# The state-space tables made during the input projection, and a recurrence step shared between DVE and POOL

## The edit

A new helper makes the transition values on DVE and, in eight lots of eight groups, the products of `fs` and `cs` on POOL, during the input projection, from parameters that now come laid out as the engines need them. The two lots ahead of the rotation and the six behind it are stored to memory outside the core. The input ring has three slots instead of four. When the experts of layer 0 are nearly through, both tables are loaded into ring slots that have come free. The S5 layer is one stage: TensorE turns the loaded `fs` into its own place, copies are spread over ACT and DVE and the sort over three engines. In each recurrence step POOL makes the two products with the imaginary part and DVE the other product and the sums. The four state outputs leave behind the Gelu, and the last two blocks of the gated unit's weights are asked for before the S5 layer ends.

```diff
+class S5Weights:
...
+        self.t0, self.t1, self.fs = (mix[:, i, 512:MIX_W] for i in range(3))
+        self.raw = [spare[:, 512 * b:512 * (b + 1)].rearrange("p (k c g) -> p k c g", k=4, c=C5) for b in range(2)]
...
+    def load(self, sp):
+
+        sp.dma_start(self.lam[:], self.k.i["s5_lam"]).then_inc(self.loaded, 16)
+
+    def scalar(self, act):
+
+        S, v = self.k.nc.scalar, self.values()
+        act.wait_ge(self.a_ok, 1)
+        S.activation(v["sn"], v["a2"], ACT.Sin).then_inc(self.e2, 1)
+        S.activation(v["sh"], v["a2"], ACT.Sin, scale=0.5).then_inc(self.e2, 1)
+
...
+        dve.wait_ge(self.loaded, 16)
+        exp("dt", lam[:, 2])
+        do("x", "lr", "dt", ALU.mult)
+        do("ang", "li", "dt", ALU.mult)
...
+            own.inc(tt(f[0], ar[:, j], cor, ALU.mult))
+            own.do(tt(f[1], ai[:, j], coi, ALU.mult))
+            own.do(tt(wr[:, j], f[0], f[1], ALU.subtract))
+            own.inc(tt(f[0], ar[:, j], coi, ALU.mult))
+            own.do(tt(f[1], ai[:, j], cor, ALU.mult))
+            own.do(tt(wi[:, j], f[0], f[1], ALU.add))
+        own.inc(V.tensor_copy(self.a8[:, 0], ar[:, CH]))
+        own.do(V.tensor_copy(self.a8[:, 1], ai[:, CH]))
+        own.inc(V.tensor_scalar(wi[lo], wi[lo], -1.0, None, ALU.mult))
+        own.inc(V.tensor_scalar(ar[hi], ar[hi], -1.0, None, ALU.mult))
+        own.do(V.tensor_scalar(ai[:], ai[:], -1.0, None, ALU.mult))
+        dve.sem_inc(self.ready, 1)
+
+    def raw_load(self, pool, n):
+
+        pool.dma_start(self.raw[n % 2].rearrange("p k c g -> p (k c g)"), self.k.i["s5_bc"][:, n]).then_inc(self.raw_in[n % 2], 16)
+
+    def lot(self, pool, n):
+
+        G, own, raw = self.k.nc.gpsimd, self.own, self.raw[n % 2]
+        g = slice(GL * n, GL * (n + 1))
+        t0, t1 = (t.rearrange("p (s c g) -> p s c g", s=CH, c=C5) for t in (self.t0, self.t1))
+
+        def base(i):
+            return raw[:, i].unsqueeze(1).broadcast_to([P, CH, C5, GL])
+
+        def power(a, first):
+            return a[:, first:first + CH, g].unsqueeze(2).broadcast_to([P, CH, C5, GL])
+
+        pool.wait_ge(self.raw_in[n % 2], 16 * (n // 2 + 1))
+        own.inc(G.tensor_tensor(t0, base(0), power(self.wr, 0), ALU.mult))
+        own.do(G.tensor_tensor(t1, base(1), power(self.wi, 0), ALU.mult))
+        if n:
+            pool.wait_ge(self.fs_out, 16 * n)
+        own.do(G.tensor_tensor(self.fs.rearrange("p (g s c) -> p s c g", g=GL, s=CH), t0, t1, ALU.add))
+        pool.dma_start(self.k.d["s5_fs"][:, n * 1024:(n + 1) * 1024], self.fs).then_inc(self.fs_out, 16)
+        own.inc(G.tensor_tensor(t0, base(2), power(self.ar, 1), ALU.mult))
+        own.do(G.tensor_tensor(t1, base(3), power(self.ai, 1), ALU.mult))
+        if n:
+            pool.wait_ge(self.cs_out, 16 * n)
+        own.inc(G.tensor_tensor(self.cs[:, :, 0, :].rearrange("p g c -> p c g"), raw[:, 2],
+                                self.ar[:, 0, g].unsqueeze(1).broadcast_to([P, C5, GL]), ALU.mult))
+        own.do(G.tensor_tensor(self.cs[:, :, 1:, :].rearrange("p g s c -> p s c g"), t0, t1, ALU.add))
+        if n + 2 < LOTS5:
+            self.raw_load(pool, n + 2)
+        pool.dma_start(self.k.d["s5_cs"][:, n * 1152:(n + 1) * 1152], self.cs[:].rearrange("p g s c -> p (g s c)")).then_inc(self.cs_out, 16)
+
+    def gpsimd_first(self, pool):
+
+        self.own = Own(pool, self.own_p)
+        for n in range(2):
+            self.raw_load(pool, n)
+        pool.wait_ge(self.ready, 1)
+        pool.dma_start(self.k.d["s5_a8"], self.a8[:].rearrange("p a g -> p (a g)")).then_inc(self.a8_out, 16)
+        for n in range(2):
+            self.lot(pool, n)
+
+    def gpsimd_rest(self, pool):
+
+        for n in range(2, LOTS5):
+            self.lot(pool, n)
+        pool.wait_ge(self.a8_out, 16)
+        pool.wait_ge(self.fs_out, 16 * LOTS5)
+        pool.wait_ge(self.cs_out, 16 * LOTS5)
...
-    NB, SLOTS_IN = 384, 4
+    NB, SLOTS_IN = 384, 3
...
                 for n in range(SLOTS_IN, BLOCKS):
-                    sp.wait_ge(done[2], n // 2 - 1)
+                    sp.wait_ge(done[2], (n - SLOTS_IN) // 2 + 1)
                     sp.dma_start(wr[:, n % SLOTS_IN], w[:, :, n * NB:(n + 1) * NB]).then_inc(w_ready[n % SLOTS_IN], 16)
...
+                weights.gpsimd_first(pool)
...
                     pool.sem_inc(S["roped"], 1)
+                weights.gpsimd_rest(pool)
...
+                    if n == 0:
+                        weights.scalar(act)
...
+                weights.vector(dve)
                 dve.wait_ge(tables, 48)
...
+                if after:
+                    after(sp, y_done)
...
-def s5_layer(k, zT, gain, rows, glu, room):
...
-def s5_prepare_phase(k, s, loaded, raws, s0_loaded, stored):
...
-def s5_scan_phase(k, s, zT, glu):
...
+def s5_phase(k, place, arena, tables_in, zT, gain, rows, glu):
...
+        FS_DVE = (5, 7, 9, 11, 13, 15)
+        SORTS = {"act": (0, 1, 2), "dve": (3, 4), "pool": (5, 6, 7)}
...
-        def power(eng, own, out, base, j, buf, g):
-
-            n = g.stop - g.start
-            t = [prod[:, buf + i, :, g] for i in range(2)]
-            for i, a in enumerate((s["ar"], s["ai"])):
-                own.inc(eng.tensor_tensor(t[i], base[:, i, :, g], a[:, j, g].unsqueeze(1).broadcast_to([P, C5, n]), ALU.mult))
-            own.sync()
-            own.do(eng.tensor_tensor(out[:, g].rearrange("p g c -> p c g"), t[0], t[1], ALU.add))
-
-        def powers(eng, own, buf, tokens, steps, fs_sem, cs_sem):
-            for quarter in range(4):
-                for i in tokens:
-                    power(eng, own, fs[:, :, i, :], s["pb"], CH - 1 - i, buf, slice(quarter * G5 // 4, (quarter + 1) * G5 // 4))
-                eng.sem_inc(fs_sem, 1)
-            for j in steps:
-                power(eng, own, s["cs"][:, :, j, :], s["pc"], j, buf, slice(0, G5))
-            eng.sem_inc(cs_sem, 1)
+        def sort(copy, i):
+            copy(xg.rearrange("q (g s c) -> q g s c", s=CH, c=C5)[:, :, CH - 1 - i, :],
+                 xc[:, i * D:(i + 1) * D].rearrange("q (g c) -> q g c", c=C5)).then_inc(q["sorted"], 1)
+
...
+                for t in range(TILES):
+                    sp.wait_ge(q["normed"], t + 1)
+                    sp.dma_start(rows[t], xn[0:ROWS[t], t, :]).then_inc(q["stored"], 16)
+                sp.wait_ge(q["stored"], 16 * TILES)
+                sp.dma_start(xc, k.d["xn"].rearrange("(q s) d -> q (s d)", s=CH)).then_inc(q["chunks"], 16)
+                sp.wait_ge(q["own_ps"], KC)
                 for n in range(2):
                     load_glu(k, glu, sp, n)
+                sp.wait_ge(q["cross"], 16)
+                sp.wait_ge(q["fin_ok"], 1)
+                for n in range(2, 4):
+                    load_glu(k, glu, sp, n)
...
+                pool.wait_ge(q["chunks"], 16)
+                for i in SORTS["pool"]:
+                    sort(G.tensor_copy, i)
+                pool.wait_ge(q["sorted"], CH)
+                own.do(G.memset(pad, 0.0))
+                pool.wait_ge(q["b0_ok"], 1)
...
+                k.clear_within(pool)
+                def skip(t):
+                    pool.wait_ge(q["kk_ok"], 2 * t + 2)
+                    G.tensor_tensor(kk[:, t, 0, :], kk[:, t, 0, :], dd[:, t], ALU.add).then_inc(q["skip"], 1)
+
+                for n in range(PCH):
+                    pool.wait_ge(q["step"], n + 1)
+                    G.tensor_tensor(t1[:, 0], x[:, n, 1], a8[:, 1], ALU.mult).then_inc(q["turn"], 1)
+                    G.tensor_tensor(t1[:, 1], x[:, n, 0], nai, ALU.mult).then_inc(q["turn"], 1)
+                    if n >= 4 and (n - 4) % 3 == 0 and (n - 4) // 3 < KC:
+                        skip((n - 4) // 3)
...
+                pe.wait_ge(tables_in, 32)
+                pe.wait_ge(q["b0_ok"], 1)
+                for m in range(16):
                     if m >= 2:
-                        pe.wait_ge(copied, m - 1)
+                        fs_there(pe, m - 2)
                     for i in range(4):
                         g = 4 * m + i
-                        last = nc.tensor.transpose(ps[:, m % 2, i * P:(i + 1) * P], s["fs"][:, g * P:(g + 1) * P], k.ident[:])
-                    last.then_inc(turned, 1)
+                        last = nc.tensor.transpose(ps[:, m % 2, i * P:(i + 1) * P], fs[:, g * P:(g + 1) * P], k.ident[:])
+                    last.then_inc(q["turned"], 1)
...
+                pe.wait_ge(q["sorted"], CH)
+                fs_there(pe, 15)
...
+                    both_there(pe, "u_copied", min(m // 2 + 1, 7))
                     for i in range(4):
                         g = 4 * m + i
-
-
                         for h in range(2):
                             last = nc.tensor.matmul(ps[64 * h:64 * h + 64, 2 + g // 12, (g % 12) * NCH:(g % 12 + 1) * NCH],
-                                                    turned_fs[:, m % 4, i * P + 64 * h:i * P + 64 * h + 64], s["u"][:, g, :],
-                                                    start=True, stop=True)
-                    last.then_inc(contrib, 1)
```

(167 more changed lines are left out.)

519 lines of the change are left out of this document (212 added, 307 removed).

## What the kernel has to compute

```python
def _s5_mixer(u, s0_re, s0_im, lam_re, lam_im, log_dt, b_re, b_im, c_re, c_im, d_skip, w_glu, b_glu):
    ...
    dt = jnp.exp(log_dt.astype(f32))[:, None]
    mag = jnp.exp(lr * dt)
    ang = li * dt
    ab_re = mag * jnp.cos(ang)
    ab_im = mag * jnp.sin(ang)
    ...
    bb_re = co_re[..., None] * br - co_im[..., None] * bi
    bb_im = co_re[..., None] * bi + co_im[..., None] * br
    ...
    A_re, A_im, X_re, X_im = lax.associative_scan(_complex_affine_combine, (a_re, a_im, bu_re, bu_im), axis=1)
    ...
    y = (jnp.einsum('gcp,ntgp->ntgc', c_re.astype(f32), x_re)
         - jnp.einsum('gcp,ntgp->ntgc', c_im.astype(f32), x_im)).reshape(n, t, D_MODEL)
    y = y + d_skip.astype(f32) * uf
    zg = jax.nn.gelu(y)
    hg = zg @ w_glu.astype(f32) + b_glu.astype(f32)
    out = hg[..., :D_MODEL] * jax.nn.sigmoid(hg[..., D_MODEL:])
```

## The kernel as it stood

| what | value |
|---|---|
| profiled execution | 1628.54 us, span 1626.3 us |
| busy, share of the span | PE 77%, DVE 35%, ACT 14%, POOL 5% |
| PE busy, 20 to 180 us (input projection) | all of it |
| DVE busy in the input projection | 1.11 us of 20 to 40, 1.67 of 40 to 60, 5.75 of 60 to 100, 11.69 of 100 to 140, 21.91 of 140 to 180 |
| POOL busy, 60 to 100 us (rotation) and 100 to 180 us | 7.65 us, nothing |
| S5 layer, start of its norm to start of the gated unit | about 841.6 to 1040 us |
| PE, DVE, POOL busy of 900 to 920 | 7.10, 19.51, 18.84 us |
| granted TensorE clock, 840 to 920 | 0.50 |
| DMA share, 820 to 840 | 0.13 |
| `ring<-in_moe_w`, issue to landing | 39.0 us, 2048 KB each, x151 |

### Profiler output for the unedited kernel

The page is one execution under the profiler, slowest core; times in us unless marked ns, Lnnn a source line. Parts: engine busy times, 40 slices in busy tenths (PEclk is TensorE's granted clock), DMA queues, the critical chain, the costliest instruction groups (busy, mean ns, idle before and its releaser), DMA issues. The chain is left out here.

```text
span 1626.3 us, 26390 instructions
## 1 busy us (share of the span) xinstructions
PE 1254.6 (77%) x11391; PEld 733.0 (45%) x11391; DVE 576.6 (35%) x1362; ACT 234.6 (14%) x488; POOL 78.5 (5%) x96
## 2 busy tenths in 40 slices
PE   7999887978887877867656347996888776886764
PEld 4555673335544434434325236643644443543431
DVE  1024556042332322321238999125233232132122
ACT  1010212010111001001024123302011100010001
POOL 0100102000000000000002900000000000000000
PEclk9999878986999879888875578897699998698886
DMA  7422352953999999999942002482399999999993
GB/s 241 155 78 78 116 183 91 383 224 154 425 425 425 427 426 426 426 426 424 428 147 60 1 1 86 171 366 103 142 427 426 425 427 424 427 425 426 426 427 146
DMA packets 70142, 465.21 MB, mean 286 GB/s; under 512 B 14940, under 2 KB 32604, under 8 KB 44764
## 3 DMA queue, kind: packets, MB, share of 16 engines
q1 hardware_dynamic: 67572, 461.57, 69.7%
q10 hardware_dynamic: 2448, 1.87, 0.4%
HBM read 456.70 MB, written 6.72 MB: 285 GB/s over the span
## 5 line engine op out<-in xcount | busy, mean ns | idle before, releaser
L1499 PE MATMUL gu<-ring,xgT_e 128*32 128x256 f32 x3456 | 247.9, 441 | 92.6 <-DMA ring<-in_moe_w 91.0
L1499 PEld LDWEIGHTS gu<-ring,xgT_e 128*32 128x32 f32 x3456 | 123.6, 125 | 210.4 <-issue 81.6
L1523 PE MATMUL xps<-pick_e,token_rows 128*128 128x128 f32 (+1 forms) x768 | 156.0, 339 | 5.3 <-DVEq L1711 5.3
L1786 DVE TENSOR_TENSOR hid_e<-gu,act_g_e 64x256 f32<-64x256 f32 x64 | 38.3, 598 | 321.0 <-ACT act_g_e L1683 319.7
L1523 PEld LDWEIGHTS xps<-pick_e,token_rows 128*128 128x128 f32 (+1 forms) x768 | 119.0, 212 | 45.6 <-issue 16.1
L1515 PE MATMUL yps<-ring,hidT_e 128*32 128x256 f32 x1376 | 106.4, 461 | 31.8 <-DVE hidT_e L1792 21.6
L465 PE MATMUL z_ps<-win_ring,xT 128*128 128x384 f32 x384 | 127.5, 488 | 0.8 <-PEq L235 0.8
L465 PEld LDWEIGHTS z_ps<-win_ring,xT 128*128 128x128 f32 x384 | 71.6, 190 | 49.3 <-issue 2.7
L1796 DVE COPY token_rows<-yps 32x256 f32<-32x256 f32 x64 | 26.6, 415 | 171.4 <-PE yps L1515 171.4
L1507 PE MATMUL hps<-ident,hid_e 32*64 32x32 f32 x1024 | 44.3, 227 | 45.7 <-DVE hid_e L1786 45.7
L1515 PEld LDWEIGHTS yps<-ring,hidT_e 128*32 128x32 f32 x1376 | 49.1, 126 | 66.7 <-DVE hidT_e L1792 36.4
(11 more groups left out here) (399 smaller groups left out, 1494.9 us busy)
## 6 DMA issues: line engine op xcount, KB each, us to landing
ring<-in_moe_w SPq DMA_DIRECT2D x151, 2048.0 KB, 39.0
wg_first<-in_moe_w SPq DMA_DIRECT2D x21, 2048.0 KB, 36.9
wg_rest<-in_moe_w SPq DMA_DIRECT2D x20, 2048.0 KB, 40.2
win_ring<-in_w_in_even SPq DMA_DIRECT2D x12, 1536.0 KB, 10.7
ring<-in_w_out_even SPq DMA_DIRECT2D x4, 1536.0 KB, 11.5
wg_first<-in_s_w_glu SPq DMA_DIRECT2D x2, 2048.0 KB, 10.3
wg_rest<-in_s_w_glu SPq DMA_DIRECT2D x2, 2048.0 KB, 14.3
kv<-in_cache_k SPq DMA_DIRECT2D x8, 256.0 KB, 3.4
```

The costliest lines, as they stand in the source:

```text
L1499: last = nc.tensor.matmul(out[STRIP[q], 0:WIDE], x[:, c, :], units[half][:, at:at + WIDE], start=c == 0, stop=c == KC - 1)
L1523: last = nc.tensor.matmul(xps[:].rearrange("p a b -> p (a b)")[:, c * n:(c + 1) * n], xn[0:r, t, c * P:(c + 1) * P], rows_of[0:r, t, 0:n], ...
L1786: V.tensor_tensor(by_turn(hid[HI, :]), columns(gu[b % 2][HI, 0:WIDE]), columns(act_g[HI, :]), ALU.mult).then_inc(hidden, 1)
```

## A guess before measuring

The prediction took the layer to be bound by a chain on one engine at a time, not by transfers. It summed 1629.9 - 67 + 5 + 5 + 7 = 1580 us, with 1558 to 1600 holding it 8 times in 10.

## Timing with the edit

The kernel now needs 3.0% less time.

The changed kernel takes 1579.64 us (median of 4 runs, 1577.06 to 1583.49) against 1629.05 us: a ratio of 0.9699, 95% interval 0.9675 to 0.9724, so 49 us less. The profiled execution of it took 1577.91 us, with a span of 1576.1 us against 1626.3.

A forecast was written before the change was run, and what follows sets the result against it.

The forecast's parts named there:

- The stretch ahead of the recurrence: S5 layer, norm to recurrence: table making leaves the path, sort at 874, contributions at 902, recurrence at 907; 67 us less.
- an idle time before the layer: Before the S5 layer: the two tables, 9 MB, are reloaded in the nearly idle 820 to 840 us.
- The recurrence: S5 recurrence: two POOL products, two handoffs and the last DVE sum make a step about 1.4 us, not 1.25; 5 us more.
- The outputs: End of the S5 layer: the state outputs now leave after the Gelu; about 5 us more.
- The input projection: Input projection: POOL makes eight lots of 15 to 17 us, ending near 180 to 195; 7 us more.
- late rotation and slower DVE operations: Input projection: TensorE is busy throughout, so both cost directly; 7 us together.
- POOL and DVE holding each other up: Projection and recurrence: 24 us lots add 55 us, 1.9 us steps add 20; kernel near 1640 us; chance of slower 0.04.

## Review

### Why the forecast was right, and where two of its terms were not

**The main cause.** The kernel is 49 us faster because the two tables are no longer multiplied out between the S5 layer's norm and its recurrence. With only those products and sums taken out of the kernel before (constant fills in their place), the recurrence began 82.9 us after the layer's start instead of 132.6, and the whole took 1581.4 us against 1630.0. That is 49.7 us of path. The changed kernel begins its recurrence 57.9 us after the start, 74.7 us less, and gives a third of it back elsewhere.

**The stretch ahead of the recurrence: 67 us forecast, 74.7 measured.** The forecast had the right mechanism, the table making gone from the path, but the course it gave for what stays there is off at each step, and the errors partly cancel. It placed the sort 32 us after the layer's start, behind the 16 groups of table turns. That was the wrong limit: the turns were over after 18 us, and the sort began after 25.6 us, when the chunks of tokens landed, 12 us from their request. From the sort to the first contributions it gave 28 us, and they took 11.1; from there to the recurrence it gave 5 us, and they took 21.3. It also had the tables loaded in an idle time before the layer; the last one landed 3 us after the layer's start, which the late chunks hid. Of the 74.7, 49.7 is the table making, shown by the kernel before without it. The other 25 is the rest of the restaged layer. No run isolates its parts; the traces show that the parameter turns and the copies behind them are gone, that the table is turned while the chunks are on their way and not in turn with the contributions, and that ACT and DVE share the copies. Only 2.7 us of the 25 lie ahead of the sort, which began 28.3 us after the start before.

**The recurrence: 5 us longer forecast, 3.6 measured.** Right, and for the forecast's reason, two POOL products and two hand-overs in each step. A shared step is 1.37 us against 1.25; the forecast had 1.4. POOL's two products take 0.42 and 0.49 us, more than the 0.37 that it reckoned for each, and DVE waits 0.29 us for the second of them in nearly every step, so POOL sets the step. With both products back on DVE the 32 steps took 39.9 us instead of 43.7. In the whole time, 1578.3 against 1579.6 us, this is not resolved.

**The outputs: 5 us forecast, 5.5 measured.** Right. The state outputs are requested behind the Gelu, the last of them at 989.0, and the stage waits until they have landed, 3.1 us later: from the last of the 16 output copies to the next stage 14.0 us against 9.5.

**The input projection: 7 us forecast, 18.3 measured.** This is the term that was mis-sized. The forecast reckoned POOL's own time, and that was right: a lot takes 17 us, the rotation starts at 78 and the last store is asked for at 188.6. It named late rotation and slower DVE operations, and gave them 7 us together without working out a stall. What it did not put into the sum is that DVE's operations with two inputs in core memory stand still while POOL multiplies. It had POOL and DVE holding each other up only as the way in which it could fail, with POOL's lots stretched from 17 to 24 us; in fact POOL hardly slowed, and DVE paid. A subtraction took 5.30 us instead of 0.69, an operation of the retention rotation 5.42 instead of 0.42, and TensorE, which had waited for nothing between 60 and 187 us, waited 11.7 us and ran slower behind each wait. With the arithmetic of six of the eight lots left out, and all their transfers kept, DVE's durations were those of before, the projection ended 10 us earlier and the kernel took 1567.2 us; of the 8 us that were left, 4 belong to the late rotation and 4 to a wait for weights that only this variant had. The late rotation's 4 us are in the changed kernel too: TensorE waited 1.9 us, and with the slow block behind this wait it had fallen back by 3.8. Starting the rotation one lot earlier took this away and gained nothing (1580.5 us): POOL's lots then ended 11 us later and held up more of DVE's last work, so that TensorE was through 5.5 us earlier but waited 8.9 us for DVE, and the projection ended 1.8 us later.

**What made the total agree.** The forecast said -67 + 5 + 5 + 7 = -50 us. The traces say -74.7 + 3.6 + 5.5 + 18.3, less 0.2 between the projection and the S5 layer, which is -47.5, and -2.7 behind it. The -2.7 has no known cause: in the six profiled kernels that part lasts 583.5 to 589.8 us without an order in it. So the direction and the main term were reasoned rightly, but that the total was met this closely is luck: two errors, 8 us and 11 us, cancelled.

### What to carry to other kernels

Work moved under a busy stage was not free here, because the engine that took it held up another engine on the stage's own chain: look for operations of DVE with two inputs in core memory that TensorE waits for before giving POOL long back-to-back operations there. Size what stays of a stretch by what ends each wait there, here first a 12 us load and not TensorE. And a step-by-step recurrence gained nothing from a second engine that needed 0.42 + 0.49 us for two products which the first did in 0.22 us each, on the step's own chain.

### What the runs showed of the hardware

- Queued POOL products shut out DVE's two-input operations, at little cost to POOL. A DVE operation on two inputs in core memory that was recorded as starting 0.09 us before a POOL product ended only after that product and the next (4.7 us in all), and then lengthened the third POOL operation by 0.34 us. The same happened at 155.09 us (5.42 instead of 0.42, over products of 2.36 and 2.35 us) and, with one lot ahead of the rotation, at 183.17 (5.22). DVE operations with one input, or with one of two inputs in the accumulation memory, kept their durations beside POOL (a reduction 0.69 us, the scaling of the attention output 0.42). The Trainium skill, "SBUF — State Buffer", section "Who interferes with whom", says that a DVE instruction with two SBUF inputs (SBUF is the core memory) contends with a GpSimd instruction that reads SBUF. The trace agrees on which operations collide. The same page of the Trainium skill, section "SBUF: two separate sides", says that whichever of the two starts first gets the shared pair for the whole instruction, and the other fully blocks. In the trace the hold went over two queued POOL instructions, 4.7 us, with DVE's operation recorded first; which of them was in fact issued first, the record does not show.
- A stall costs TensorE more than its length. Behind each of its waits of 1.9 us or more in the projection, the next block of 16 matmuls was slow: 7.02, 6.56 and 6.71 us behind waits of 1.9, 2.7 and 7.1; 7.12 behind 2.2 with the late lots empty; 7.61 behind 7.0 with one lot ahead of the rotation; 5.33 to 5.43 elsewhere. In the 20 us with the wait of 7.1 the granted clock was 0.83, and 1.00 in the same 20 us before, so part of it ran at 1.2 GHz.
- A small POOL operation has no fixed price beside DVE. The skip term's sum, 128 x 64 elements, took 0.32 us in the shared recurrence, where it started while DVE waited, and 0.32 to 0.46 us (mean 0.38) with the recurrence on DVE alone, whose two-input operations follow each other without a pause. The two products of the shared recurrence, of the same size, took 0.42 and 0.49 us.
